# First pairs of own-row products spread between the long steps of an eight-core hybrid layer, and the first head pair's scores moved one unit later

### What does this kernel compute?

```python
h = layernorm(x) * (1 + scale_c) + shift_c              # (1024, 2048)
rq, rk, rv, rg, hq, hf, hi, hg = split(h @ w_in)        # 4 retention heads, 8 HGRN2 heads
# HGRN2, per head:
f = lb + (1 - lb) * sigmoid(hf); k = (1 - lb) * sigmoid(-hf)
S_t = diag(f_t) @ S_{t-1} + outer(k_t, hi_t);  o_t = S_t.T @ hq_t
hgo = rmsnorm(o) * hg_norm_w * silu(hg)
ret = rmsnorm(retention(rotary(rq), rotary(rk), rv)) * silu(rg)
y = concat(ret, hgo) @ w_out
out = layernorm(ALPHA * x + gate_c * y) * ln_w + ln_b
```

### What does the change do?

Unit and step are written (unit, step). `Q0` is `hq 0`, `H1` is `hf 1`, `V1` is `hi 1`, the unit of the second values. Before, the 32 slots of the two own pairs lay two to a step in `Q0` and `H1`, beside five long steps. Now a table gives the products of each step of `Q0`, `H1` and `V1`: six own slots come first, the five long steps of the second forget product come earlier, steps 4 to 7 of `H1` hold nothing, the last five slots of the second pair and the eight own-gate slots lie between the eight long steps of the values. The 64 blocks of the gate's matrix begin in `V1` and not in `H1`. The scores, state, output and gate of the first head pair are placed in `H1` and `V1` at later steps, its level factors have a buffer of their own, and the second pair's chain is placed up to one step later. The diff is cut: left out are the moves of single chain calls by a step on VectorE and ScalarE for the second pair, the buffer's declaration beyond its name, and its uses.

```diff
 
 H1 = UNIT_NO["hf", 1]
 PART_STEPS = 3
-PART_AT = {(UNIT_NO["hq", 0], 2): 3, (UNIT_NO["hq", 0], 5): 4, (H1, 0): 5, (H1, 4): 6, (H1, 7): 7}
+Q0, V1 = UNIT_NO["hq", 0], UNIT_NO["hi", 1]
+
+FIRST_PAIR, SECOND_PAIR = ([(kind, u, kp) for kp in range(STEPS) for kind in ("own", "also")] for u in (Q0, H1))
+FORGET1, VALUES1, GATES1 = ([(kind, u, kp) for kp in range(STEPS)] for kind, u in (("all", H1), ("all", V1), ("own", V1)))
+SPREAD = {
+    (Q0, 0): FIRST_PAIR[0:3],
+    (Q0, 1): FIRST_PAIR[3:6],
+    (Q0, 2): FORGET1[3:4] + FIRST_PAIR[6:8],
+    (Q0, 3): FIRST_PAIR[8:9],
+    (Q0, 4): FORGET1[4:5] + FIRST_PAIR[9:11],
+    (Q0, 5): FIRST_PAIR[11:12],
+    (Q0, 6): FORGET1[5:6] + FIRST_PAIR[12:14],
+    (Q0, 7): FIRST_PAIR[14:16],
+    (H1, 0): FORGET1[6:7] + SECOND_PAIR[0:2],
+    (H1, 1): FORGET1[7:8] + SECOND_PAIR[2:4],
+    (H1, 2): SECOND_PAIR[4:8],
+    (H1, 3): SECOND_PAIR[8:11],
+    **{(H1, n): [] for n in range(4, STEPS)},
+    (V1, 0): VALUES1[0:1] + SECOND_PAIR[11:13],
+    (V1, 1): VALUES1[1:2] + SECOND_PAIR[13:15],
+    (V1, 2): VALUES1[2:3] + SECOND_PAIR[15:16],
+    (V1, 3): VALUES1[3:4] + GATES1[0:1],
+    (V1, 4): VALUES1[4:5] + GATES1[1:3],
+    (V1, 5): VALUES1[5:6] + GATES1[3:5],
+    (V1, 6): VALUES1[6:7] + GATES1[5:7],
+    (V1, 7): VALUES1[7:8] + GATES1[7:8]}
 
 OWN_AT = {}
 for _u, (_kind, _i, _all, _own) in enumerate(UNIT):
...
 SECOND_HALF = (("hv", 0), ("hg", 0), ("rg", 0), ("rg", 1), ("rg", RET_HEADS - 1))
 
 
-GATE_UNIT, GATE_BLOCKS = UNIT_NO["hf", 1], D // 512
+GATE_UNIT, GATE_BLOCKS = V1, D // 512
 GATE_STEPS = NK * GATE_BLOCKS
-GATE_TWICE = [(UNIT_NO["hi", 1], _kp) for _kp in range(6)] + [(UNIT_NO["hf", 2], _kp) for _kp in (2, 3)]
-
-
-def all_step_at(u, kp):
-
-    if u == H1 or (u, kp) in PART_AT:
-        return (H1, PART_AT[u, kp]) if (u, kp) in PART_AT else None
-    return (u, kp) if UNIT[u][2] is not None else None
+GATE_TWICE = [(UNIT_NO[kind, i], kp) for i in (2, 3) for kind in ("hf", "hi") for kp in (2, 3, 6, 7)]
+
+
+def products_at(u, kp):
+
+    if (u, kp) in SPREAD:
+        return SPREAD[u, kp]
+    _, _, all_col, own_col = UNIT[u]
+    steps = [("all", u, kp)] if all_col is not None else []
+    if own_col is not None:
+        steps.append(("own", u, kp))
+    if u in ALSO:
+        steps.append(("also", u, kp))
+    return steps
 
 
 FRONT_RING = []
...
         continue
     for _kp in range(STEPS):
         RING_FIRST[_u, _kp] = len(RING_STEPS)
-        if all_step_at(_u, _kp):
-            RING_STEPS.append(("all", *all_step_at(_u, _kp)))
-        if _own is not None:
-            RING_STEPS.append(("own", _u, _kp))
-        if _u in ALSO:
-            RING_STEPS.append(("also", _u, _kp))
+        RING_STEPS += products_at(_u, _kp)
         if GATE_UNIT <= _u <= UNIT_NO["rk", 0]:
             _first = sum(len(gates) for gates in GATE_AT.values())
             GATE_AT[_u, _kp] = [_first + g for g in range(2 if (_u, _kp) in GATE_TWICE else 1)]
...
     for _job, (_kind, _i, _n) in (("ret_qk", QK_AT[_q]), ("ret_scores", SCORES_AT[_q]), ("ret_sums", SUMS_AT[_q])):
         _side(UNIT_NO[_kind, _i], _n, _job, _q)
 for _u, _step, _jobs in (
-        (0, 0, ("qturn",)), (0, 1, ("kturn0", "kturn1")), (0, 2, ("kturn2", "kturn3")),
-        (0, 4, ("scores0",)), (0, 6, ("scores1", "hg_state")), (0, 7, ("hg_o",)), (1, 4, ("mix",))):
+        (0, 0, ("qturn", "kturn0", "kturn1")), (0, 1, ("kturn2", "kturn3")), (0, 2, ("hg_state",)),
+        (1, 2, ("scores0",)), (1, 3, ("scores1",)), (1, 4, ("hg_o",)), (2, 0, ("mix",))):
     for _job in _jobs:
-        _side(UNIT_NO["hf", 1] + _u, _step, _job, 0)
-for _n in range(1, HG_HEADS // 2):
+        _side(H1 + _u, _step, _job, 0)
+for _u, _step, _jobs in (
+        (0, 4, ("qturn",)), (0, 6, ("kturn0", "kturn1")), (0, 7, ("kturn2", "kturn3")),
+        (1, 1, ("scores0",)), (1, 2, ("scores1", "hg_state")), (1, 3, ("hg_o",)), (1, 6, ("mix",))):
+    for _job in _jobs:
+        _side(V1 + _u, _step, _job, 1)
+for _n in range(2, HG_HEADS // 2):
     for _u, _step, _jobs in (
             (0, 4, ("qturn",)), (0, 5, ("kturn0", "kturn1")), (0, 6, ("kturn2", "kturn3")),
             (1, 0, ("scores0",)), (1, 1, ("scores1", "hg_state")), (1, 2, ("hg_o",)), (1, 5, ("mix",))):
...
                         own_step("own", u, kp)
                 continue
             for kp in range(STEPS):
-                if all_step_at(u, kp):
-                    all_step(*all_step_at(u, kp))
-                if u in ALSO:
-                    pair_step("own", u, kp)
-                    pair_step("also", u, kp)
-                elif own_col is not None:
-                    own_step("own", u, kp)
+                for step in products_at(u, kp):
+                    if step[0] == "all":
+                        all_step(*step[1:])
+                    elif step[1] in ALSO:
+                        pair_step(*step)
+                    else:
+                        own_step(*step)
                 beside(u, kp)
 
 
...
             if n:
                 wait_filled(act, "hg_o", n - 1)
             fn(qe[:], b_own[:], ACT.Exp)
-            fn(lev[:], lev[:], ACT.Exp).then_inc(lev_exps, 1)
+            fn(lev_of(n)[:], lev_of(n)[:], ACT.Exp).then_inc(lev_exps, 1)
 
         def hf_chain(i, kp):
 
-            if kp == 0:
+            if kp == 0 and i >= 2:
                 wait_filled(act, "qturn", i - 1)
                 forget_exps(i, UNIT_NO["hf", i])
                 read_own(("hq", i), q_raw[:])
...
                     read_own(("hv", 0), v_buf[:, NPRE, :])
                 elif n == 1:
                     copy_hq(0)
+                elif n == 3:
+                    forget_exps(1, H1)
+                elif n == 4:
                     level_exps(0)
-                elif n == 7:
                     copy_state("hg_state", 0)
             elif kind == "hi":
                 hf_chain(i, n)
-                if i == 1 and n == 0:
+                if i == 1 and n == 3:
+                    wait_filled(act, "qturn", 0)
+                    read_own(("hq", 1), q_raw[:])
                     read_own(("hg", 0), g_raw[:])
+                elif i == 1 and n == 5:
                     copy_o("hg_o", 0, 0)
-                elif i == 1 and n == 1:
                     gate_sigmoid(g_raw[:], ("hg", 0), 0)
+                elif i == 1 and n == 6:
                     head_rstd(0, 2)
-                elif i == 1 and n == 4:
+            elif kind == "hf" or (kind, i) == ("rk", 0):
+                if (kind, i, n) == ("hf", 2, 1):
                     copy_mixed(0)
-            elif kind == "hf" or (kind, i) == ("rk", 0):
-                if u:
-                    hi_chain(i - 1 if kind == "hf" else HG_HEADS // 2 - 1, n)
+                hi_chain(i - 1 if kind == "hf" else HG_HEADS // 2 - 1, n)
                 if kind == "rk" and n == STEPS - 1:
                     make_trig()
             elif (kind, i) == ("rk", 1):
...
         def level_args(n):
 
             dve.wait_ge(b_ready, n + 1)
-            dve.wait_ge(kdec_ready, n + 1)
+            if n:
+                dve.wait_ge(kdec_ready, n + 1)
+            else:
+                wait_filled(dve, "kturn2", 0)
+                wait_filled(dve, "kturn3", 0)
             for i, m in enumerate(LEVELS):
                 bv = b_own[:].rearrange("p (n h m) -> p n h m", h=2, m=m)
-                lv = lev[:, i, :].rearrange("p (n h m) -> p n h m", h=2, m=m)
+                lv = lev_of(n)[:, i, :].rearrange("p (n h m) -> p n h m", h=2, m=m)
                 mid = bv[:, :, 0, m - 1:m].to_broadcast([P, P // m, m])
                 tt(lv[:, :, 0, :], mid, bv[:, :, 0, :], ALU.subtract)
                 last = tt(lv[:, :, 1, :], bv[:, :, 1, :], mid, ALU.subtract)
...
                     running_decay(0)
                     cumulate_logs(0)
             elif (kind, i) == ("hf", 1):
-                if n == 1:
-                    level_args(0)
                 if n in (1, 2):
                     copy_keys(0, 2 * n - 2)
                     copy_keys(0, 2 * n - 1)
-                elif n in (4, 6):
-                    select_scores(0, n // 2 - 2)
+                elif n == 3:
+                    level_args(0)
             elif kind == "hi":
                 hf_chain(i, n)
-                if i == 1 and n == 0:
+                if i == 1 and n in (2, 3):
+                    select_scores(0, n - 2)
+                elif i == 1 and n == 5:
                     head_squares(2, 0)
-                elif i == 1 and n == 2:
+                elif i == 1 and n == 7:
                     gate_heads(2, g_raw[:], 0)
             elif kind == "hf" or (kind, i) == ("rk", 0):
                 if u:
...
```

More of the change, by code:

```diff
@@ L246 @@
 SPLIT_ORDER += [("out", 0, j) for j in range(OUT_LEAD, len(OUT_ORDER))]
-FIRST_ON_DVE = {(UNIT_NO["hq", 0], 4)} | {(H1, n) for n in (0, 1, 2, 3, 5, 7)}
-FIRST_ON_ACT = {(H1, n) for n in range(STEPS)}
+FIRST_ON_DVE = {(Q0, 4), (H1, 1), (H1, 2), (H1, 3)}
+FIRST_ON_ACT = {(Q0, 1), (Q0, 2), (H1, 3), (V1, 3)}
 LO_ON_POOL = 4
```

(38 more changed lines are left out.)

### What did one profiled run look like?

How to read it: one execution, slowest core, us unless ns; L and a number is a source line. 1 busy time by engine, 2 the same in 40 slices (tenths; PEclk the granted TensorE clock), 3 DMA queues, 4 the chain that set the end, 5 groups by cost and what they waited for, 6 DMA issues and landing times.

```text
span 867.9 us, 12811 instructions; the slowest of 8 cores (847.0 to 867.9 us)
## 1 busy us (share of the span) xinstructions
PE 817.2 (94%) x5009; PEld 739.0 (85%) x5009; DVE 550.6 (63%) x826; ACT 395.2 (46%) x664; POOL 193.2 (22%) x205
## 2 busy tenths in 40 slices
PE   2769999998899999999999999999999999999993
PEld 2758899876799988999889999999999888887882
DVE  5999988577448454265442574446558567774878
ACT  3745443753464222543223632235347455553770
POOL 3401120035002400023000150545013423220340
PEclk9978888989989999999999999999998998999887
DMA  9999998365445333333243334344373654542992
GB/s 281 341 340 322 336 324 284 98 169 170 135 142 147 125 97 127 132 120 110 74 138 117 110 110 134 99 158 122 110 212 133 195 163 130 168 128 75 303 316 82
DMA packets 75372, 149.22 MB, mean 172 GB/s; under 512 B 7448, under 2 KB 24176, under 8 KB 69808
## 3 DMA queue, kind: packets, MB, share of 16 engines
q1 hardware_dynamic: 74368, 146.99, 53.3%
q0 software_dynamic: 224, 1.31, 0.5%
q10 hardware_dynamic: 720, 0.10, 0.1%
HBM read 147.33 MB, written 1.05 MB: 171 GB/s over the span
## 4 chain that ended last, share of the span: by engine, by line
PE 83%; DVE 8%; DMA 3%; issue 2%; ACT 2%; DVEq 1%; POOL 0%; ACTq 0%; POOLq 0%
PE main L777 54%; PE own L777 13%; PE sc L777 10%; PE aux L777 4%; DMA ada_in<-w_mod 2%; DVE ada_in L1651 2%; DVE w_low L1675 1%; DMA w_raw<-w_pack 1%; DVE stats L1659 1%; DVE h_lo L1684 1%; PE sc L1034 1%; DVE x_in L1651 1%; DVE g_s L1876 0%; PE main L791 0%; DVE z L2095 0%
## 5 line engine op out<-in xcount | busy, mean ns | idle before, releaser
L1675 DVE TENSOR_TENSOR w_low<-w_raw,w_high 128x512 fp32r<-128x512 f32 x229 | 171.2, 778 | 157.4 <-ACT w_high L1225 156.7
L1225 ACT ACTIVATE w_high<-w_raw 128x512 fp32r<-128x512 f32 x242 | 148.0, 627 | 238.5 <-DMA w_raw<-w_pack 234.3
L777 PE MATMUL main<-w_high,h_hi 128*128 128x256 f32 x640 | 185.4, 290 | 0.0
L777 PE MATMUL main<-w_high,h_lo 128*128 128x256 f32 x640 | 183.8, 287 | 0.0
L777 PE MATMUL main<-w_low,h_hi 128*128 128x256 f32 x640 | 183.7, 287 | 0.0
L777 PEld LDWEIGHTS main<-w_high,h_hi 128*128 128x128 f32 x640 | 126.3, 197 | 0.6 <-DVE w_low L1675 0.3
L777 PEld LDWEIGHTS main<-w_low,h_hi 128*128 128x128 f32 x640 | 126.3, 197 | 0.3
L777 PEld LDWEIGHTS main<-w_high,h_lo 128*128 128x128 f32 x640 | 126.3, 197 | 0.0
L777 PE MATMUL main<-h_hi,w_high 128*128 128x512 f32 x232 | 95.5, 412 | 9.7 <-DVE h_lo L1684 8.4
L777 PE MATMUL main<-h_lo,w_high 128*128 128x512 f32 x232 | 93.9, 405 | 0.0
L777 PE MATMUL main<-h_hi,w_low 128*128 128x512 f32 x232 | 93.8, 404 | 0.0
(11 more groups left out here) (362 smaller groups left out, 1705.3 us busy)
## 6 DMA issues: line engine op xcount, KB each, us to landing
w_raw<-w_pack SPq DMA_DIRECT2D x224, 256.0 KB, 3.6
ada_in<-w_mod SPq DMA_DIRECT2D x20, 1024.0 KB, 17.7
w_raw<-w_gate SPq DMA_DIRECT2D x64, 256.0 KB, 3.6
x_in<-w_mod SPq DMA_DIRECT2D x12, 1024.0 KB, 17.1
ew_raw<-w_out SPq DMA_DIRECT2D x33, 256.0 KB, 7.1
x_in<-x SPq DMA_DIRECT2D x8, 1024.0 KB, 17.7
x_raw<-x SPq DMA_DIRECT2D x16, 448.0 KB, 4.2
w_raw<-w_out SPq DMA_DIRECT2D x18, 256.0 KB, 9.6
```

What stands on the lines that cost most here:

```text
L777: return nc.tensor.matmul(*a, skip_group_check=True, **k)
L1225: fn(high_of(step), raw_of(step), ACT.Copy).then_inc(w_hi_ready, 1)
L1675: tt(low_of(step), raw_of(step), high_of(step).bitcast(F32), ALU.subtract).then_inc(w_lo_ready["dve"], 1)
```

### How fast was the old version?

| | before |
|---|---|
| median of 3 runs | 868.28 us (864.97 to 869.97) |
| the profiled execution, its time / span of the slowest core | 869.74 / 867.9 us |
| spans of the eight cores | 847.0 to 867.9 us, granted clock 0.969 to 0.927 |
| PE busy, 12,811 instructions in all | 817.2 us, 94% |
| DVE / ACT / POOL busy | 550.6 / 395.2 / 193.2 us |
| PE busy of 25 us, at 175 to 200 / 200 to 225 / 225 to 250 us | 23.31 / 19.55 / 25.00 us |
| DVE busy in the same three | 19.12 / 19.00 / 11.08 us |
| DMA busy share in the same three | 0.59 / 0.74 / 0.34 |
| PE busy of 400 us, at 300 to 700 us | 400.00 us |

### What did the forecast say?

The prediction took the feeding of TensorE by VectorE and ScalarE splits as the bound where the change acts. From 868.3 us it took 8.1 for waits and slowed matmuls and added 2.5 for new dry places: 862.7 us, range 857 to 870.

### What happened to the run time?

Run time stayed within half a per cent, up by 0.42%.

The changed kernel took 870.65 us (median of 21 runs) against 866.83 us for the kernel before, measured beside it. The ratio is 1.0042, 95% interval 1.0029 to 1.0055: slower by 0.42%, or 3.8 us. The forecast was 862.7 us, with a range of 857 to 870 us. The profile shown here is of a run of 870.65 us, core 6, 868.9 us from first to last instruction. The profile of before had fallen in a run of 869.74 us in which cores 4 to 7 were disturbed, so waits are compared, and stretches of the run on cores 0 to 3, but not the two spans.

The account below looks back on a forecast made before the run.

Parts of the forecast that it names:

- What bounded the stretch: Own-row slots of the second pair's units: TensorE runs dry awaiting VectorE's low halves, five waits, 5.8 and 1.3 us.
- The forecast gain: Whole kernel: 8.1 us saved less 2.5 us given back, from 868.3 to 862.7 us.
- the gate blocks' removal: Second forget unit: eight gate blocks, each a transfer block and a VectorE addition, taken out, helping remove 7.1 us of waits.
- The statement that TensorE is never idle after this stretch: Outside the own-slot stretch TensorE is practically never idle before the last stage, so time saved there reaches the end.
- The charge for new dry places: Seven own slots in steps 2 and 3 of the second forget unit, six at the head: 2 to 3 us given back.
- The rival: Values unit: both head pairs' chains meet, five small TensorE jobs wait 2 us each, 872 us; slower by over 0.5%: 0.12.
- The clock: Six or seven matmuls after the longest gap ran at 0.63 against 0.40 us each; some 1 us more to save.

### Why was the prediction wrong?

**Forecast and outcome.** Forecast: 862.7 us, 0.6% faster. Measured: 870.65 us against 866.83 us, ratio 1.0042 (1.0029 to 1.0055), just outside the range of 857 to 870 us and on the other side of the kernel before.

**What bounded the stretch was read rightly.** TensorE did run dry among the own slots because VectorE's low halves came late. With the change the 7.1 us of waits at 187 to 223 us shrank to 0.56 us on the core profiled. Up to the third head pair's sum over the keys, at about 420 us, the changed kernel was 3.9 to 7.1 us ahead on cores 0 to 3. The forecast gain was there: with only the gate blocks laid at other steps, cores at a granted clock of about 0.98 took 840.5 us against 848.6 us for the kernel before.

**The step that failed: the gate blocks' removal was booked as a pure gain.** The prediction said that eight gate blocks leave the second forget unit, and gave nothing for where they go. There are 64, and now they go into 48 steps, so that 16 steps of the next four units carry two; before, eight steps did, six of them in `hi 1`. The splits run seven ring blocks ahead; two gate blocks in a step make those seven reach less far. In steps 6 and 7 of `hi 3` this pushed the split of the second long step of `rk 0` behind the selection of the last head pair's scores, for which VectorE has to wait until TensorE has finished the step before. TensorE then waited 4.24 us at 530 us, with about 2 us more by the lower clock after it, and 0.63 and 1.21 us at two other unit boundaries. This is the main cause of the loss:

- With the gate blocks moved alone, and every product and score left in place, the kernel was slower by 0.51% (0.23 to 0.79), with the wait of 4.24 us there on all eight cores.
- With the same 16 doubled steps laid at other steps, the stretch between the third and the fourth head pair's sums took 114.1 to 114.8 us in place of 120.7 to 124.8 us, where the kernel before has 114.1 to 115.2 us, and cores at a granted clock of about 0.98 took 840.5 us in place of 849.3 us.
- With the gate blocks left where they had been, that stretch took 114.1 to 114.2 us too, and the kernel was faster than before: ratio 0.9929 (0.9880 to 0.9977), in which different shares of slower-clocked cores have a part, and 845.8 against 848.6 us for cores at a granted clock of about 0.98.

Laying them two steps earlier instead only moved the waits (3.28 and 3.23 us, beside GpSimd's products), so the place counts and not the number of doubled steps.

**The statement that TensorE is never idle after this stretch, so that what is saved reaches the end, failed with it.** It was true of the kernel before from this stretch to the last stage. But no idle time means no slack in the lead of the splits either, and the change took from that lead in four units that the forecast had not looked at.

**The charge for new dry places was of the right kind, in the wrong place and too small.** I gave 2 to 3 us for six own slots at the head and seven in the middle of the second forget unit. They cost 0.56 us and nothing. The cost was at the end of `hi 1`, the unit of the second values: VectorE has the second pair's key copies (1.16 us) and the first pair's gate (0.71 and 0.85 us, with the gaps between) ahead of reading the unit's banks, and TensorE waits 3.16 us. With the gate of the heads ahead of the key copies, and the doubled gate steps two steps earlier, this wait was 1.7 to 2.5 us, against 3.0 to 3.2 us with the latter alone. With the gate blocks moved alone it was at most 0.4 us, and with the products and chains moved alone 2.9 to 4.0 us, so it comes with these.

**The rival named the right unit and the wrong mechanism.** It had five small jobs of TensorE wait 2 us each in `hi 1`, 872 us in all. The jobs there hardly waited (0.53 us at one, a step later); that the total came out near 872 us, by other waits, is a coincidence.

**The clock was undersized on both sides.** About 1 us was booked as saved, for matmuls slowed after the longest old gap. The slowed matmuls shown there follow a wait of 1.52 us, not the longest, which is 2.20 us at 222 us; that one had a stretch of lower clock behind it too. Core 7 of the kernel before:

```profile
190.00:192.50 2.50, 2.50 (x7) 1.92 (x7) 2.50 (x3) 0.00 (x0) 2.50 (x2) 0.50 0.61 158
222.50:225.00 2.50, 2.50 (x11) 2.02 (x12) 2.33 (x4) 1.36 (x3) 0.00 (x0) 0.74 0.72 261
225.00:227.50 2.50, 2.50 (x16) 2.50 (x15) 1.31 (x4) 0.63 (x1) 0.00 (x0) 0.57 0.79 256
```

That is 1.3 + 0.7 + 1.1 us, some 3 us. The new waits are longer: after 4.24 us TensorE's matmuls started 0.21 us apart and not 0.12 for close to 5 us, about 2 us lost, and after 3.16 us the granted clock was 0.66 over 5 us, 1.7 us lost.

**The sum as measured, and what stays open.** Gained: 7.1 - 0.6 us of waits and some 3 us of clock, 9.5 us. Lost: 3.2 + 1.7, 0.5, 0.6, 1.2 and 4.2 + 2 us, 13.4 us. That makes 3.9 us slower where 3.8 us were measured. So close an agreement is in part luck. It takes core 7 of before and core 6 of the changed kernel; on other cores of before the clock after the old waits cost from nothing to 3.4 us, and the granted clock from 150 to 220 us differs between them (0.88 to 0.95). On the chip where the changed kernel was run again, its cores at a granted clock of about 0.98 were only 0.7 us slower than those of the kernel before, 849.3 against 848.6 us, so the size of the loss differs between chips, and why is open.

The early gain needs both halves of the change, as far as runs on three chips can be compared. At a granted clock of 0.95 or more in this stretch, the gate blocks moved alone left 5.2 and 4.4 us of the early waits on two cores, and the products and chains moved alone left 4.5 to 6.8 us on eight; the kernel before had 6.1 to 8.1 us at 0.88 to 0.95, and with both the waits for a low half were 0.5 to 1.3 us, at 0.95 to 1.00.

### What carries over to other kernels?

When a fixed-depth ring feeds several kinds of blocks, moving some of them changes the lead of all the others: list, for every step, which splits are made in it before and after, and look for one that has slid behind a wait on the very step it must serve. A step with an extra block is cheap in mid-unit and dear where the helper engine first waits for the main one, at unit ends and beside scans. A wait of 3 to 4 us in a run of matmuls was worth about half as much again by the lower clock after it. Waits of 0.5 to 1.2 us on the core profiled cost only themselves; in the kernel before, waits of 1.5 to 2.2 us cost 1.3 to 1.8 us more on one core and nothing more on another.

### What did the hardware show that was not expected?

- VectorE stood still while GpSimd multiplied two tensors from SBUF. With the doubled gate steps moved two steps earlier, VectorE's gate additions began at 381.25 us and two took 3.54 us; GpSimd's product ran 381.26 to 383.38 us. Two splits begun at 384.70 us took 3.16 us; GpSimd's second product ran 384.17 to 386.72 us. Alone they take 0.75 and 0.69 us each, so each pair lost about 2 us, the overlap with GpSimd. The Trainium skill ("SBUF — State Buffer", section Who interferes with whom) states that a VectorE instruction with two SBUF inputs contends with a GpSimd one that reads SBUF, as a lock and not as a shared bandwidth; the overlaps agree.
- On the chips of the experiments a core either kept a granted clock of about 0.81 from 75 to 220 us or had mostly 0.95 to 1.00 there; from 235 us on nearly all had 0.98 to 1.00. With the doubled gate steps laid at other steps, cores 0 and 1 had 0.81 from 150 to 220 us, and the six others 1.00. It came with the kernel before as with the variants, as the mean clocks of its cores, 0.95 or 0.98, show, and was worth 858.7 against 848.6 us for the kernel before on one chip. What decides between the two isn't shown by these runs.
